# Cross-attention output as probabilities times (memory values times output weights), with feature-major memory values and a reordered gated attention

### What does this kernel compute?

```python
def cross_attn(hn, mk, mv, w_q, w_o):
    q = (hn @ w_q).reshape(b, t, X_HEADS, X_HD)
    s = einsum('bthd,bmhd->bhtm', q, mk) * (X_HD ** -0.5)
    p = softmax(s, axis=-1)
    o = einsum('bhtm,bmhd->bthd', p, mv).reshape(b, t, D_MODEL)
    return o @ w_o

def layer(x, ...):
    # mixer: one input projection, a gated short convolution and a gated recurrence
    # o = rmsnorm(recurrence output) * silu(r), then w_out
    m, conv_new, s_new = mixer(rmsnorm(x, nm), ...)
    h = x + m
    h = h + cross_attn(rmsnorm(h, nx), mk, mv, w_xq, w_xo)
    # silu(conv3(h @ w_g) + b) * (h @ w_u), then w_d
    f, ffn_new = conv_ffn(rmsnorm(h, nf), ...)
    return h + f, ...
```

### Which lines change?

- Memory values are kept feature-major (`mvT`) like the keys, and are written out in that form.
- The slab of `w_xo` for a head is first multiplied with that head's memory values (`vw`: 16 matmuls of 512 columns, four ScalarE copies into the space of the head's query rows); the output product then takes the probabilities, which are written where the queries of the prompt tokens were, with two matmuls for each chunk. The 64 sample columns keep the former form, four matmuls over the head's output (`wo_mms`). The products of probabilities and values (`pv`) for the prompt tokens are gone. The residual add of the middle chunk is split into a ScalarE copy and a GpSimd add.
- In the last output product GpSimd takes the sums of squares while slabs remain.
- In the recurrence the copy of the state and the masked keys of a sequence are made one sequence ahead (`prep`).
- In the opening, two more value tiles are computed inside the loop over the input blocks; the preparation of the memory tokens and its statistics move behind other work; the gate weights come as two half-size slabs.

```diff
@@ -538,7 +538,7 @@
             ring.add(w_k[3], KC, 128)
         add_mem(1)
     for j in range(4):
-        ring.add(w_r[j], KC, 256)
+        add2(w_r[j])
     for j in range(8):
         for u in range(3):
             ring.add(w_conv[j][:, u * KC * 128:(u + 1) * KC * 128], KC, 128)
...
@@ -642,8 +642,8 @@
         g1_k(BK[0], xa, k, C3)
         S.mms([(BK[1 + ci][:, 0:b - a], wk[:, k, :], RA[:, k, a:b], k == 0, k == KC - 1) for ci, (a, b) in enumerate(C3)])
         S.mms([(BK[4 + t // 2][:, (t % 2) * 256:(t % 2 + 1) * 256], RA[:, k, TILES[1 + t][0]:TILES[1 + t][0] + 128], wv0(k),
-                k == 0 and t % 2 == 0, k == KC - 1) for t in range(4)])
-    stats([acc0], C3, [BK[7], BK[6]], lnb, rstd)
+                k == 0 and t % 2 == 0, k == KC - 1) for t in range(6)])
+    stats([acc0], C3, [BK[7]], lnb, rstd)
 
     def rcols(row, tiles, c0, bank):
         S.mms([(bank[0:n, i:i + 1], row[0:1, a:a + n], onesf[0:1, 0:1], True, True) for i, (a, n) in enumerate(tiles)])
...
@@ -729,20 +729,12 @@
             for j in range(2):
                 js = slice(j * 128, (j + 1) * 128)
                 ks = range(8 * u, 8 * u + 8)
-                if c < 8:
-                    S.mms([(b3[:, j, :], w(k)[:, js], memT[k], k == 0 and j == 0, k == KC - 1) for k in ks])
-                else:
-                    S.mms([(b3[:, j, :], memT[k][:, js], w(k), k == 0 and j == 0, k == KC - 1) for k in ks])
+                S.mms([(b3[:, j, :], w(k)[:, js], memT[k], k == 0 and j == 0, k == KC - 1) for k in ks])
             ring.free(ids[u])
-        if c < 8:
-            TT(og[:, :, :], b3, rstdm[:, :].unsqueeze(1).broadcast_to([128, 2, 256]), MUL)
-            AC(mkT[:, 2 * c:2 * c + 2, :], og[:, :, :])
-        else:
-            cc = c - 8
-            for j in range(2):
-                A_(og[:, j, :], b3[:, j, :], AF.Copy, scale=rcol[:, 20 + j:21 + j])
-                TS(mvb[:, j, cc * 256:(cc + 1) * 256], b3[:, j, :], rcol[:, 20 + j:21 + j], MUL)
-        dst = o_mk[:, c, :] if c < 8 else o_mv[:, c - 8, :]
+        TT(og[:, :, :], b3, rstdm[:, :].unsqueeze(1).broadcast_to([128, 2, 256]), MUL)
+        cc = c % 8
+        AC((mkT if c < 8 else mvT)[:, 2 * cc:2 * cc + 2, :], og[:, :, :])
+        dst = (o_mk if c < 8 else o_mv)[:, cc, :]
         S.store('sp', dst.rearrange("p (j m) -> p j m", j=2), og[:, :, :])
 
     def xpa(k):
...
@@ -867,15 +859,14 @@
     vo = lambda h: (lambda t: vt[:, t, h * 256:(h + 1) * 256])
     for k in range(8):
         pre_load(k)
-    b56 = nb()
     held.update((1, 2, 3))
-    v_mms(b56, wv0, RA, TILES, 5)
+    rot[0] = 1
     rcols(rstd, TILES, 0, nb())
     g1_out(BK[0], g1T, rstd, C3)
     pre_steps(3)
     v_evict(BK[4], TILES, 1, 0, vo(0))
     v_evict(BK[5], TILES, 3, 0, vo(0))
-    v_evict(b56, TILES, 5, 0, vo(0))
+    v_evict(BK[6], TILES, 5, 0, vo(0))
     bks = {}
 
     def mid0():
...
@@ -930,28 +921,25 @@
         kp_out(bkp[ci][:, 0:b - a], a, b)
     v_pre(wv0, 0, 4)
     held.clear()
-    mem_prep(0)
     gate_pre(1)
     v_pre(wv0, 4, 8)
     free2(iv0)
-    mem_prep(1)
     kh_T()
-    mem_prep(2)
+    mem_prep(0)
     S_pre(0)
     k_pre(wk1)
     ring.free(ik1)
+    mem_prep(1)
     v_pre(wv1, 0, 4)
-    bm = nb()
-    S.mms([(bm[:, 0:256], onesf[:, :], memst[:, k, :], k == 0, k == 1) for k in range(2)])
-    A_(rstdm[:, :], bm[:, 0:256], AF.Ln, scale=1.0 / D, bias=EPS)
-    A_(rstdm[:, :], rstdm[:, :], AF.Exp, scale=-0.5)
+    mem_prep(2)
     kh_T()
     gate_main(2)
     v_pre(wv1, 4, 8)
     free2(iv1)
     bm = nb()
-    S.mms([(bm[:, j:j + 1], rstdm[0:1, j * 128:(j + 1) * 128], onesf[0:1, 0:1], True, True) for j in range(2)])
-    AC(rcol[:, 20:22], bm[:, 0:2])
+    S.mms([(bm[:, 0:256], onesf[:, :], memst[:, k, :], k == 0, k == 1) for k in range(2)])
+    A_(rstdm[:, :], bm[:, 0:256], AF.Ln, scale=1.0 / D, bias=EPS)
+    A_(rstdm[:, :], rstdm[:, :], AF.Exp, scale=-0.5)
     mem_slab()
     gate_pre(2)
     mem_slab()
...
@@ -1014,16 +1002,16 @@
 
     def conv_gen():
         for j2 in range(4):
-            i, w = ring.get()
+            ids, w = get2()
             for j in range(2):
                 jj = 2 * j2 + j
                 t_ = (t1, t2)[jj % 2]
                 for ci, (a, b) in enumerate(C3):
-                    S.mms([(pa[:, ci, 0:b - a], w[:, k, j * 128:(j + 1) * 128], RA[:, k, a:b], k == 0, k == KC - 1) for k in range(KC)])
+                    S.mms([(pa[:, ci, 0:b - a], w(k)[:, j * 128:(j + 1) * 128], RA[:, k, a:b], k == 0, k == KC - 1) for k in range(KC)])
                     TT(t_[:, a:b], pa[:, ci, 0:b - a], rstd[:, a:b], MUL)
                     if ci == 2:
                         if j == 1:
-                            ring.free(i)
+                            free2(ids)
                         A_(t_[:, :], t_[:, :], AF.Silu)
                         TS(RB[:, 8 + jj, :], t_[:, :], glan[:, jj:jj + 1], MUL)
                     yield
...
@@ -1086,16 +1074,19 @@
         h, vc = b_ // 2, b_ % 2
         S.mms([(pb[:, b_ // 4, (b_ % 4) * 68:(b_ % 4 + 1) * 68], vt[0:68, 0, b_ * 128:(b_ + 1) * 128], Am[0:68, h, 0:68], True, True),
                (pb[:, b_ // 4, 272 + (b_ % 4) * 4:276 + (b_ % 4) * 4], Sbb[0][:, h, vc * 128:(vc + 1) * 128], qt[:, h, 64:68], True, True)])
+    def prep(s_):
+        if s_ < NSEQ:
+            AC(sbs[s_ % 2][:, :, :], s0(s_)[:, :, :])
+        TS(khm[s_ % 2][0:68, :, :], khat[0:68, :, :], selm[0:68, s_:s_ + 1], MUL)
+
+    prep(0)
     for s_ in range(NSEQ):
         s2 = s_ % 2
-        AC(sbs[s2][:, :, :], s0(s_)[:, :, :])
-        TS(khm[s2][0:68, :, :], khat[0:68, :, :], selm[0:68, s_:s_ + 1], MUL)
+        prep(s_ + 1)
         fill(1)
         S.mms([(pc[:, b_ * 64 + 4 * s_:b_ * 64 + 4 * s_ + 4], sbs[s2][:, b_ // 2, (b_ % 2) * 128:(b_ % 2 + 1) * 128],
                 qt[:, b_ // 2, 4 * s_:4 * s_ + 4], True, True) for b_ in range(8)])
         ds_mm(khm[s2], 68, 0)
-        if s_ == NSEQ - 1:
-            TS(khm[0][0:68, :, :], khat[0:68, :, :], selm[0:68, 16:17], MUL)
         st_upd(s0(s_), 9 + s_)
         S.store('sp', o_gla_s[s_].rearrange("p (h v) -> p h v", h=4), s0(s_)[:, :, :])
         if 4 <= s_ < 14:
...
@@ -1243,10 +1234,36 @@
         while norms:
             norms.pop(0)()
 
+    def vw(w, p, banks):
+        for c in range(2):
+            for mc in range(2):
+                bank = banks()
+                S.mms([(bank, mvT[:, 4 * p + k, mc * 128:(mc + 1) * 128], w[:, k, c * 512:(c + 1) * 512], k == 0, k == 3) for k in range(4)])
+                AC(RB[:, 4 * p + 2 + mc, 68 + 512 * c:580 + 512 * c], bank)
+
+    def wo_mms(pset, w, p, j, ci):
+        a, b = C3[ci]
+        js = slice(j * 128, (j + 1) * 128)
+        it = []
+        if ci == 0:
+            it = [(pset[:, 0, 0:64], w[:, k, js], RB[:, 4 * p + k, 0:64], k == 0, k == 3) for k in range(4)]
+        lo = max(a, 64)
+        it += [(pset[:, ci, lo - a:b - a], RB[:, 4 * p + 2 + mc, 68 + j * 128:196 + j * 128], RB[:, 4 * p + mc, lo:b],
+                mc == 0 and ci > 0, mc == 1) for mc in range(2)]
+        S.mms(it)
+
+    tn = [0]
+
     def wo_unit(w, p, dm, j):
         for ci, (a, b) in enumerate(C3):
-            S.mms([(pa[:, ci, 0:b - a], w[:, k, j * 128:(j + 1) * 128], RB[:, 4 * p + k, a:b], k == 0, k == 3) for k in range(4)])
-            TT(RH[:, dm, a:b], pa[:, ci, 0:b - a], RH[:, dm, a:b], ADD)
+            wo_mms(pa, w, p, j, ci)
+            if ci == 1:
+                tn[0] += 1
+                t_ = tmp[:, tn[0] % 2, 0:b - a]
+                AC(t_, pa[:, ci, 0:b - a])
+                TT(RH[:, dm, a:b], t_, RH[:, dm, a:b], ADD, eng='pool')
+            else:
+                TT(RH[:, dm, a:b], pa[:, ci, 0:b - a], RH[:, dm, a:b], ADD)
 
     def fill_slab(kind, h, n):
         i, w = ring.get()
...
@@ -1259,6 +1276,7 @@
                 if j == 0:
                     flush()
         else:
+            vw(w, h - 1, lambda: pb[:, pbank(), :])
             for j in range(8):
                 wo_unit(w, h - 1, 8 * n + j, j)
                 if j == 0:
...
@@ -1287,7 +1305,7 @@
                 S.trs([(pcb[:, (mc * 2 + i) * 128:(mc * 2 + i + 1) * 128],
                         Pt[:, tp % 2, i * 256 + mc * 128:i * 256 + (mc + 1) * 128], identb[:, :])
                        for mc in range(2) for i in range(2)])
-                AC(PT[:, :, 256 * tp:256 * tp + 256], pcb[:, 0:512].rearrange("p (c t) -> p c t", c=2))
+                AC(RB[:, 4 * h:4 * h + 2, 68 + 256 * tp:324 + 256 * tp], pcb[:, 0:512].rearrange("p (c t) -> p c t", c=2))
             return tr
 
         def kgroup(g):
...
@@ -1296,17 +1314,6 @@
                     g == 0 and dc == 0, False) for dc in range(4) for s4 in range(4)])
             ring.free(i)
 
-        def pv(n):
-            dc, q = n // 2, n % 2
-            bk = pbank()
-            a = 512 * q
-            S.mms([(pb[:, bk, :], mvb[:, mc, h * 512 + dc * 128:h * 512 + (dc + 1) * 128], PT[:, mc, a:a + 512], mc == 0, mc == 1)
-                   for mc in range(2)])
```

(35 more changed lines are left out.)

### What did one profiled run look like?

How to read it: one execution, slowest core, us unless ns; L and a number is a source line. 1 busy time by engine, 2 the same in 40 slices (tenths; PEclk the granted TensorE clock), 3 DMA queues, 4 the chain that set the end, 5 groups by cost and what they waited for, 6 DMA issues and landing times.

```text
span 2102.4 us, 33575 instructions; the slowest of 8 cores (2095.1 to 2102.4 us)
## 1 busy us (share of the span) xinstructions
PE 1985.1 (94%) x13826; PEld 1282.1 (61%) x13826; DVE 947.4 (45%) x1428; ACT 469.9 (22%) x753; POOL 332.2 (16%) x320
## 2 busy tenths in 40 slices
PE   4979998989999999889989999999999999999996
PEld 2657876656666655555545666666666666666654
DVE  4743321546653323445765644334333433434338
ACT  5542312212322222101162011011101101111022
POOL 1531110011111000000001112011102201121134
PEclk9999999999999999999999999999999999999999
DMA  9636897875338558899973344343434344343425
GB/s 249 174 81 98 140 173 135 194 181 107 61 71 209 105 101 143 157 156 154 169 139 61 67 75 72 69 79 63 81 62 79 65 76 71 71 76 65 95 41 171
DMA packets 50535, 233.23 MB, mean 111 GB/s; under 512 B 5408, under 2 KB 12112, under 8 KB 34128
## 3 DMA queue, kind: packets, MB, share of 16 engines
q0 software_dynamic: 29328, 170.38, 48.0%
q1 hardware_dynamic: 21056, 60.71, 8.9%
HBM read 378.47 MB, written 22.96 MB: 191 GB/s over the span
## 4 chain that ended last, share of the span: by engine, by line
PE 81%; DMA 7%; DVE 5%; issue 2%; ACT 2%; POOL 1%; SPq 0%; DVEq 0%; ACTq 0%; POOLq 0%
PE pa L154 46%; PE pb L154 31%; DMA s_ws<-w_xo 3%; PE pd L154 2%; DMA s_stg<-x_all 2%; PE pc L154 2%; DMA s_ws<-w_xq 2%; DVE s_RH L428 1%; POOL s_accp L416 1%; DVE s_RH L416 1%; DMA s_s0b<-state_gla 1%; DVE s_accf L416 1%; DMA s_ws<-w_r 1%; ACT s_scr L409 0%; DVE s_scr L678 0%
## 5 line engine op out<-in xcount | busy, mean ns | idle before, releaser
L154 PE MATMUL pa<-s_RA,s_ws 128*128 128x364 bf16 x4416 | 717.1, 320 | 27.6 <-DMA s_ws<-w_xq 10.7
L154 PEld LDWEIGHTS pa<-s_RA,s_ws 128*128 128x128 bf16 x4416 | 427.8, 98 | 287.1 <-issue 43.0
L154 PE MATMUL pb<-s_RA,s_ws 128*128 128x364 bf16 x2320 | 374.4, 317 | 1.3 <-DVE s_RB L428 1.3
L154 PE MATMUL pa<-s_RB,s_ws 128*128 128x364 bf16 (+2 forms) x2016 | 325.8, 317 | 4.1 <-DMA s_ws<-w_xo 2.2
L154 PEld LDWEIGHTS pb<-s_RA,s_ws 128*128 128x128 bf16 x2320 | 224.5, 97 | 135.5 <-issue 2.3
L154 PEld LDWEIGHTS pa<-s_RB,s_ws 128*128 128x128 bf16 x2016 | 194.7, 97 | 122.7 <-issue 8.3
L154 PE MATMUL pb<-s_RB,s_ws 128*128 128x364 bf16 (+2 forms) x1536 | 251.8, 318 | 5.7 <-DMA s_ws<-w_xo 3.4
L416 DVE TENSOR_TENSOR s_RH<-pa,s_RH 128x364 f32<-128x364 f32 (+3 forms) x224 | 161.2, 725 | 129.4 <-PE pa L154 119.8
L154 PEld LDWEIGHTS pb<-s_RB,s_ws 128*128 128x128 bf16 x1536 | 148.8, 97 | 95.8 <-issue 8.8
L416 DVE TENSOR_TENSOR s_gs<-pa,s_rstdf 128x1092 f32<-128x1092 f32 x44 | 57.0, 1296 | 260.3 <-PE pa L154 256.2
L428 DVE SCALAR_TENSOR_TENSOR s_cc<-s_gs,s_cf,s_cc 128x1027 f32<-128x1027 f32 (+3 forms) x176 | 125.1, 771 | 68.7 <-ACT s_cc L409 68.7
(11 more groups left out here) (408 smaller groups left out, 1686.4 us busy)
## 6 DMA issues: line engine op xcount, KB each, us to landing
s_ws<-w_fgu POOLq DMA_DIRECT2D x44, 1024.0 KB, 8.4
s_ws<-w_fd POOLq DMA_DIRECT2D x22, 1024.0 KB, 8.4
s_ws<-cache_mem_k POOLq DMA_DIRECT2D x14, 1024.0 KB, 12.2
s_ws<-w_conv POOLq DMA_DIRECT2D x24, 512.0 KB, 6.8
s_ws<-cache_mem_v POOLq DMA_DIRECT2D x12, 1024.0 KB, 12.8
s_RH<-x_all SPq DMA_DIRECT2D x16, 546.0 KB, 27.0
s_ws<-w_xk POOLq DMA_DIRECT2D x16, 512.0 KB, 9.0
s_ws<-w_xv POOLq DMA_DIRECT2D x16, 512.0 KB, 10.0
```

The costliest lines, as they stand in the source:

```text
L154: last = pe.matmul(o, lhsT=l, rhs=r, start=st, stop=sp, skip_group_check=True)
```

### How fast was the old version?

| what | value |
|---|---|
| timed executions | 2107.62 and 2458.89 us |
| profiled execution, its time | 2103.43 us |
| its span on the slowest core | 2102.4 us |
| spans of the 8 cores | 2095.1 to 2102.4 us, granted clock 0.984 to 0.985 |
| TensorE busy | 1985.1 us, 94% |
| VectorE busy | 947.4 us, 45% |
| ScalarE busy | 469.9 us, 22% |
| GpSimd busy | 332.2 us, 16% |
| chain that ended last | TensorE 81%, DMA 7%, VectorE 5%, ScalarE 2% |
| weights of `w_xo` and `w_xq` in that chain | 3% and 2% |

### Faster or slower?

The edit saved 0.63% of the run time.

The kernel with the change takes 2092.7 us (median of 11 runs) against 2107.6 us (10 runs): ratio 0.9937, 95% interval 0.9926 to 0.9947, so 0.6% faster, some 13 us. The forecast was 2078 us. The profiled execution took 2092.45 us. The argument rests on stage times of the profiled executions, and the single times given for the experiments are of these executions too.

What follows compares the result with a forecast made beforehand. Transfers were taken to bound cross-attention and TensorE the work before it. Terms -10 -2 -6 -7 -2 -3 +1 = -29 us from 2105 gave 2076, set at 2078 us for waits that only move; range 2058 to 2096.

Steps and rivals of the forecast that it cites:

- Ahead of cross-attention: Before attention: TensorE sets the pace, so waits reordered away count in full; terms -6, -7, -2, -3 and +1 us.
- The wait behind the memory preparation: Before attention: TensorE's 9.1 us wait for the ScalarE copy behind the memory preparation should mostly go, -6 us.
- The half-size gate weights: Before attention: the 6.9 us wait for gate weights falls with half-size transfers, -2 us.
- The recurrence's copies one sequence ahead: Gated recurrence: waits for state and key copies, 5.4 and 3.6 us, should mostly go, -7 us.
- the opening: Opening, which waits for inputs: two value tiles, 32 matmuls, moved in, -3 us, less 1 us for statistics sharing one bank.
- The heads: Cross-attention, 800 to 1060 us: held by cache and weight transfers, so at most 13 us can come out; 10 taken.
- the idle 5% of the DMA engines: Cross-attention: DMA engines 95% busy, transfers need 247 of 260 us, leaving at most 13 us to gain.
- TensorE's saving: Cross-attention: TensorE loses 33 us of work, with 39 us less over 48 blocks and 26 us given back by values times weights.
- A block of the output product: Cross-attention: 1.9 us before; afterwards 0.9 us for 2056 columns plus four narrow matmuls, 1.1 us.
- The last product: Last output product, 1060 to 1112 us: not held by TensorE alone; half of VectorE's sums move to GpSimd, -2 us.
- ScalarE's eight added copies: Last output product: ScalarE, busy 36 of 52 us, gets eight more copies, counted within the 2 us gain.
- Narrow matmuls: Output product blocks: four matmuls of 64 columns estimated at 45 ns each; slower if they cost full weight loads of 100 ns.

### Why was the prediction wrong?

The kernel became 0.6% faster, from 2107.6 to 2092.7 us, where 2078 us was forecast; the direction was right and the gain was half of what was forecast. The main cause of the measured outcome: the gain is all ahead of cross-attention, where waits of TensorE were reordered away (19.5 us on the mean of the cores), and the rewritten cross-attention gave 6 us of it back. There TensorE's 26.5 us less of work in the heads turned into 16.0 us more of waits for transfers and 10.9 us more of waits for VectorE. Built with the former cross-attention and the rest of the change, the kernel takes 2080.3 us, and its cross-attention 337.8 us instead of 346.9.

- **Ahead of cross-attention, forecast -17 us net, measured -19.5.** The mechanism, waits that count in full because TensorE sets the pace, was right; the sum came out near by luck, as the terms were mis-sized both ways. The wait behind the memory preparation, 9.1 us, was put at -6: with that order alone undone, cross-attention starts 10.6 us later and the kernel takes 2102.4 us (ratio to before 0.9992, 0.9982 to 1.0002). The wait went in full, and 1.5 us of TensorE's busy time with it, as the matmuls behind it had run at a lower clock: 0.87 granted over 40 us, 1.00 without the wait. The half-size gate weights were put at -2: with whole slabs again cross-attention starts 6.4 us later, as their wait (5.9 us on the mean of the cores) had vanished altogether. The recurrence's copies one sequence ahead were put at -7 and the opening at -2 net: if the parts add up, 19.5 - 10.6 - 6.4 = 2.5 us are left for them. The 3.6 us wait for masked keys went. The wait for the state copies stayed: the 5.4 us that the forecast counted were those of one core; on the mean of the cores it was 2.7 us and became 4.4. The opening gained nothing: on the mean of the cores the statistics of the preceding prompt tokens begin at 118.4 us before and at 119.6 after.
- **The heads, forecast -10 us, measured +2.2.** The forecast said that the transfers hold this stage, need 247 of 260 us, and so let 13 us come out, of which it took 10. That transfers hold the stage was right. The step that failed is the one from the idle 5% of the DMA engines to a gain: they stood idle as much afterwards (share 0.96 and 0.95 over 265 us, 160 and 158 GB/s). TensorE's busy time in the heads fell by 26.5 us (263.4 to 236.9, mean of the cores), and its waits for transfers rose from 16.4 to 32.4 us and those for VectorE's residual adds from 2.5 to 13.4. Halving the bytes of the cached slabs shows the transfers' part: the heads then take 263.3 us with the change and 274.1 without, instead of 293.2 and 291.0.
- **A wait for VectorE that the forecast put at nothing.** The size of TensorE's saving was about right: 33 us were forecast, its busy time fell by 26.5, part of which is longer for the lower clock (0.94 instead of 0.98), and a slab of the output product has 2.3 us less work, 14 us over six slabs, where 13 were forecast (39 us less for 48 blocks, 26 us more for values times weights). But a slab takes 13.7 us where it took 14.8. A block of the output product, forecast at 1.1 us, takes 0.99 where blocks alternate between two PSUM sets and 1.33 in the heads, where all use one set and TensorE waits for VectorE's residual add of the block before. The traces show this wait, and with half the cached bytes it stays, 12.4 us; a second set was not tried.
- **The last product, forecast -2 us, measured +4.0.** The forecast counted ScalarE's eight added copies as busy time and not by their place. The copies of the second slab stand behind gain copies and squares on ScalarE, TensorE waits 4.1 us for a bank, and VectorE stands idle 8.9 us. With these copies on VectorE the last product takes 48.3 instead of 53.6 us (49.6 before the change), and the kernel 2083.2 us. The Trainium skill, page "TensorE: Matmul & The Clock Gate", section "Architectural detail: the array is 16× 32×32, not 1× 128×128", says that ScalarE and VectorE work their queues strictly in order; by that rule a copy cannot pass the squares ahead of it, and the trace agrees: the first copy starts at 1065.20 us, behind the gain copies and the square that began at 1062.00 and 1064.19 us.

What stays open: at full transfers the new heads are 4.4 us longer than the former ones behind the same reordered front (293.2 and 288.8), where the same bytes move. Values times weights keep each `w_xo` slab's first block waiting, and the transfer issues on GpSimd now stand behind its residual adds: on core 1 of the full change TensorE leaves a slab at 906.77 us and the next issue comes at 908.27. Neither was tried alone.

### What carries over to other kernels?

Where a stage runs its DMA engines at 95%, arithmetic taken off TensorE bought idle time and a lower clock; halving the bytes in an experiment tells how much is behind that wall, and what is then still missing tells of the next one. Here that was VectorE: when a block's matmuls shrink, compare the block with the round trip through the engine that empties its PSUM bank, and give it a second set of banks if it is shorter. Look for the gain in the stages where TensorE sets the pace, and price a long wait there at a little more than its length, as the matmuls behind it run slower (10.6 us for a wait of 9.1). Take a wait's size from all cores, not from one. When a product of weights is moved ahead of a loop, count the product itself at the slab, and give its copies to an engine whose queue is empty at that moment.

### What did the runs show of the hardware?

A long wait costs more than its length. In the trace of the change the same 16 matmuls of 512 columns take 3.61 us behind a wait of 1.23 us and 5.41 us behind one of 5.77 us (core 1, TensorE's timeline):

```profile
891.28 5.41 PE L154 MATMUL pb<-s_ws,s_mvT 128*128 128x512 bf16 x16 [5.77 <-DMA s_ws<-w_xo]
...
930.40 3.61 PE L154 MATMUL pb<-s_ws,s_mvT 128*128 128x512 bf16 x16 [1.23 <-DMA s_ws<-w_xo]
```

The windows view of the two stretches has the granted clock, 0.65 and 1.00, in the third number from the end:

```profile
891.28:896.50 5.22, 5.22 (x16) 1.97 (x17) 0.00 (x0) 1.75 (x3) 0.00 (x0) 0.65 1.08 173
930.40:933.80 3.40, 3.40 (x16) 1.57 (x17) 0.00 (x0) 2.91 (x9) 0.00 (x0) 1.00 1.03 176
```

The Trainium skill, page "TensorE: Matmul & The Clock Gate", section "What's actually happening", says that a gate passes half or all of the clock's pulses by how busy TensorE has been of late; the trace agrees, with a granted clock of 0.87 over the 40 us around the 9.1 us wait and 1.00 in the same window without it.

Narrow matmuls were cheap: in the kernel with halved cached slabs four matmuls with 64 columns start at 880.40 us and the six wider ones behind them at 880.52, so the four take 0.12 us, 30 ns each, where 45 ns were estimated. A whole block of such four and six, 2312 columns, takes 0.99 us where it need not wait.
